# A hybrid decoder layer on one core: sample attention's value products one element later, the output projection begun inside the last element, input weights by columns

## The diff under test

- The first block of w_in is loaded in four slices of 128 columns, the first behind three x tiles. The first projection unit runs its first half of the tokens, then the last two x tiles are transposed, then the second half.
- The value products of element b move into the turn of element b + 1, between key transposes 1 and 2; the combining product moves behind all key transposes. ScalarE and VectorE follow (VectorE's scaling is now `normalised`).
- In the last element, halves of the first tile of the output projection run between value products and transposes, in banks 3 and 4; the two halves of w_out have semaphores of their own; the later tiles use the other pair of banks.
- The last prompt tile's squares, norm and transposes move from ahead of the first element into its turn. ScalarE's and VectorE's loops over elements are unrolled.

```diff
@@ -336,21 +337,28 @@
         def _(sp):
-            for t in range(NT - 1):
-                sp.dma_start(x[:, t, :], A["x_prompt"][0, t * P:(t + 1) * P, :]).then_inc(s_x[t], 16)
-            sp.dma_start(x[0:TS, NT - 1, :], A["x_sample"].rearrange("b s d -> (b s) d")).then_inc(s_x[NT - 1], 16)
-            for n, c in enumerate(ORDER):
+            def load_x(t):
+                if t < NT - 1:
+                    sp.dma_start(x[:, t, :], A["x_prompt"][0, t * P:(t + 1) * P, :]).then_inc(s_x[t], 16)
+                else:
+                    sp.dma_start(x[0:TS, t, :], A["x_sample"].rearrange("b s d -> (b s) d")).then_inc(s_x[t], 16)
+
+            def load_w(n, cols, done):
+                src = w_in[:, ORDER[n] * W:(ORDER[n] + 1) * W].rearrange("(k p) n -> p k n", p=P)
+                sp.dma_start(win[n % 2][:, :, cols], src[:, :, cols]).then_inc(done, 16)
+
+            for t in range(FIRST_X):
+                load_x(t)
+            load_w(0, slice(0, P), s_win0)
+            for t in range(FIRST_X, NT):
+                load_x(t)
+            for m in range(1, 4):
+                load_w(0, slice(m * P, (m + 1) * P), s_win[0])
+            for n in range(1, len(ORDER)):
                 if n >= 2:
                     sp.wait_ge(s_pj, [4, 8, 20][n - 2])
-                src = w_in[:, c * W:(c + 1) * W].rearrange("(k p) n -> p k n", p=P)
-                if n == 0:
-
-                    sp.dma_start(win[0][:, 0:KD // 2, :], src[:, 0:KD // 2, :]).then_inc(s_win0, 16)
-                    src, at = src[:, KD // 2:, :], KD // 2
-                else:
-                    at = 0
-                sp.dma_start(win[n % 2][:, at:, :], src).then_inc(s_win[n % 2], 16)
+                load_w(n, slice(0, W), s_win[n % 2])
             ck = A["cache_k"][0].rearrange("n s h d -> (n s) (h d)")
...
@@ -547,12 +555,14 @@
             values(0, lambda: q.wait_ge(s_ends, 1))
-            for i in range(NT - 1):
-                if i == 2:
-
-                    values(1, lambda: q.wait_ge(s_pj, 33))
+            def row_scale(i):
                 q.wait_ge(s_var, i + 1)
                 g.tensor_tensor(ss, ss, nhalf[:, 0:NH], ALU.pow).then_inc(s_rs, 1)
+
+            row_scale(0)
+            row_scale(1)
+            values(1, lambda: q.wait_ge(s_pj, 33))
+            row_scale(2)
             q.wait_ge(s_endc, 1)
...
@@ -586,10 +596,11 @@
             query(1)
+            row_scale(NT - 2)
+            query(2)
             for b in range(3, NB):
                 values(b, lambda: q.wait_ge(s_pvs, b - 2))
-                query(b - 1)
-            query(NB - 1)
+                query(b)
             for t in range(NT):
...
@@ -680,18 +691,18 @@
             pe.wait_ge(s_cst, 1)
-            for t in range(NT):
+            def x_transpose(t):
                 pe.wait_ge(s_x[t], 16)
                 for half in range(2):
-                    n = 2 * t + half
-                    if n >= 2:
+                    if t:
                         pe.wait_ge(s_xe[half], t)
                     for kk in range(4):
                         k = 4 * half + kk
                         last = tr(ps[:, 4 + half, kk * P:kk * P + rows(t)], x[0:rows(t), t, k * P:(k + 1) * P], ident[0:rows(t), 0:rows(t)])
                     last.then_inc(s_xtp, 1)
-            for h in range(2):
-                pe.wait_ge(s_xe[h], NT)
+
+            for t in range(FIRST_X):
+                x_transpose(t)
             unit = [0]
...
@@ -711,14 +722,27 @@
                 if n:
-                    pe.wait_ge(s_win[n % 2], 16 * (n // 2 + 1))
+                    pe.wait_ge(s_win[n % 2], 16 * (n // 2 + 1) + (0 if n % 2 else 32))
                 if c != V_:
                     for m in range(4):
                         b = bank_free()
-                        for k in range(KD):
-                            if n == 0 and m == 0 and k % (KD // 2) == 0:
-
-                                pe.wait_ge((s_win0, s_win[0])[k // (KD // 2)], 16)
+                        if n == 0 and m == 0:
+
+                            for h in range(2):
+                                if h == 0:
+                                    pe.wait_ge(s_win0, 16)
+                                    for half in range(2):
+                                        pe.wait_ge(s_xe[half], FIRST_X)
+                                else:
+                                    for t in range(FIRST_X, NT):
+                                        x_transpose(t)
+                                    for half in range(2):
+                                        pe.wait_ge(s_xe[half], NT)
+                                for k in range(KD):
+                                    last = mm(ps[:, b + h, 0:HALF], win[0][:, k, 0:P], xT[:, k, h * HALF:(h + 1) * HALF], start=k == 0, stop=k == KD - 1)
+                        if n == 0 and m == 1:
+                            pe.wait_ge(s_win[0], 48)
+                        for k in range(KD if n or m else 0):
                             for h in range(2):
...
@@ -866,17 +890,19 @@
                 last.then_inc(s_ptp, 1)
-            def sample_values(b, u, k0, k1):
-                if k0 == 0:
-                    pe.wait_ge(s_vin[b % 3], 16 * NPG * (b // 3 + 1))
-                    pe.wait_ge(s_pta, 2 * b + 2)
-                    pe.wait_ge(s_ptd, b + 1)
-                for kt in range(k0, k1):
+            def sample_values(b, u):
+                pe.wait_ge(s_vin[b % 3], 16 * NPG * (b // 3 + 1))
+                pe.wait_ge(s_pta, 2 * b + 2)
+                pe.wait_ge(s_ptd, b + 1)
+                if b:
+                    pe.wait_ge(s_oct, b)
+                else:
+                    pe.wait_ge(s_oe, NT - 1)
+                for kt in range(9):
                     for h in range(NH):
                         v = vpages[b % 3][kt][:, h * P:(h + 1) * P] if kt < 8 else vn[:, NT - 1, h * P:(h + 1) * P]
                         last = mm(ps[32 * h:32 * h + 32, 7, 0:P], pT[:, kt, 32 * h:32 * h + 32], v, start=kt == 0, stop=kt == 8)
-                if k1 == 9:
-                    last.then_inc(s_pvs, 1)
+                last.then_inc(s_pvs, 1)
             def combine(b, u):
...
@@ -887,37 +913,53 @@
             def sample(b, u, first=False, last=False):
+                if not last:
+                    keys_transpose(b + 1, 1 - u, 0)
+                    keys_transpose(b + 1, 1 - u, 1)
                 if not first:
-                    combine(b - 1, 1 - u)
+                    sample_values(b - 1, 1 - u)
                 if not last:
-                    for g in range(4):
-                        keys_transpose(b + 1, 1 - u, g)
+                    keys_transpose(b + 1, 1 - u, 2)
+                    keys_transpose(b + 1, 1 - u, 3)
                 probs_transpose(b, u, 0)
                 probs_transpose(b, u, 1)
                 if not last:
-                    keys_transpose(b + 1, 1 - u, 4)
-                    keys_transpose(b + 1, 1 - u, 5)
+                    for g in range(4, NPG):
+                        keys_transpose(b + 1, 1 - u, g)
                 probs_transpose(b, u, 2)
-                if not last:
-                    keys_transpose(b + 1, 1 - u, 6)
-                sample_values(b, u, 0, 5)
-                if not last:
-                    keys_transpose(b + 1, 1 - u, 7)
-                sample_values(b, u, 5, 9)
+                if first:
+                    o_transpose(pe, NT - 2)
+                else:
+                    combine(b - 1, 1 - u)
                 if not last:
                     sample_scores(b + 1)
             for g in range(NPG):
                 keys_transpose(0, 0, g, True)
-            o_transpose(pe, NT - 2)
             pe.wait_ge(s_dc, 2)
             sample_scores(0)
-            pe.wait_ge(s_oe, NT - 1)
             sample(0, 0, first=True)
             for b in range(1, NB - 1):
                 sample(b, b % 2)
-            sample(NB - 1, 1, last=True)
-            combine(NB - 1, 1)
+            def first_tile(half):
+
+                ks = range(KD // 2 * half, KD // 2 * (half + 1))
+                pe.wait_ge(s_wo[half], 16)
+                for h in range(2):
+                    for k in ks:
+                        last = mm(ps[:, 3 + h, :], cat[:, k, 0:P], wout[:, k, h * W:(h + 1) * W], start=k == 0, stop=k == KD - 1)
+                return last
+
+            sample_values(NB - 2, 0)
+            pe.wait_ge(s_glm, 1)
+            first_tile(0)
+            probs_transpose(NB - 1, 1, 0)
+            probs_transpose(NB - 1, 1, 1)
+            combine(NB - 2, 0)
+            probs_transpose(NB - 1, 1, 2)
+            first_tile(1).then_inc(s_op, 1)
+            sample_values(NB - 1, 1)
+
             def squares():
...
@@ -948,15 +987,18 @@
                 last.then_inc(s_lgt, 1)
-            for t in range(NT):
+            for t in range(1, NT):
                 if t >= 2:
                     pe.wait_ge(s_opr, t - 1)
+                at = 2 * ((t - 1) % 2)
```

(68 more changed lines are left out.)

## What the kernel has to compute

```python
# one layer; D=1024, 512 prompt tokens, 8 sample elements x 8 tokens, 1024 cached keys in 8 pages of 128
def _attn_sample(q, k_new, v_new, k_past, v_past, lam):
    scale = QK_DIM ** -0.5
    s_past = jnp.einsum('bqhmd,bkhmd->bhmqk', q, k_past).astype(F32) * scale
    s_new = jnp.einsum('bqhmd,bkhmd->bhmqk', q, k_new).astype(F32) * scale
    s_new = jnp.where(causal, s_new, -jnp.inf)
    w = _diff_weights(jnp.concatenate([s_past, s_new], axis=-1), lam)   # softmax of map 0 - lam * map 1
    return (jnp.einsum('bhqk,bkhv->bqhv', w[..., :P], v_past.astype(F32))
            + jnp.einsum('bhqk,bkhv->bqhv', w[..., P:], v_new.astype(F32)))
...
q, k, v, xl, gl = _split_proj(xp, w_in[l])                              # x @ w_in, 1024 x 2560
o = _head_rmsnorm(_attn_prompt(q, k, v, lam), subln_g[l], lam_init)
y_lru, h_last, cbuf = _recurrent_branch(xl, gl, ...)                    # conv, gated recurrence, gelu gate
xp = _layer_norm(DEEPNORM_ALPHA * xp + _merge(o, y_lru, w_out[l]), ln1_g[l], ln1_b[l])
...                                                                     # the same for xs with _attn_sample
f = _hier_moe(tok, ...)                                                 # top-1 group, top-2 of 32 experts of width 256
xp = _layer_norm(DEEPNORM_ALPHA * xp + f[:n_p].reshape(xp.shape), ln2_g[l], ln2_b[l])
```

## The kernel as it stood

| | |
|---|---|
| median of 3 runs | 723.55 us (723.52 to 724.85) |
| the profiled execution | 721.78 us, span 720.1 us |
| TensorE (PE) busy | 619.7 us, 86% |
| VectorE (DVE) busy | 267.2 us, 37% |
| ScalarE (ACT) busy | 158.9 us, 22% |
| DMA | 186.93 MB, mean 260 GB/s |

### Profiler output for the unedited kernel

One profiled execution on the slowest core, in us unless ns is written; L12 is line 12 of the kernel. 1 busy time (PEld: TensorE's weight loads), 2 busy tenths in 40 slices (PEclk: granted clock), 3 DMA queues, 4 the chain that ended last, 5 costly groups with the idle time before them and its releaser, 6 DMA issues.

```text
span 720.1 us, 11046 instructions
## 1 busy us (share of the span) xinstructions
PE 619.7 (86%) x3948; PEld 398.0 (55%) x3948; DVE 267.2 (37%) x566; ACT 158.9 (22%) x322; POOL 106.5 (15%) x189
## 2 busy tenths in 40 slices
PE   5999999997996798997999888989989877677684
PEld 4777676455665566664455545665656543444331
DVE  1462259227554545552633673110111011000257
ACT  2000451134336434331000101111111111111122
POOL 6000000012102633400000002211212111020000
PEclk9999999998999899999999889999999999999987
DMA  9421301238006499960792695999999999999673
GB/s 295 155 69 49 116 1 60 87 127 326 1 1 239 151 367 374 378 263 1 297 405 114 240 423 192 398 416 414 415 417 414 418 419 416 415 418 416 265 285 126
DMA packets 54031, 186.93 MB, mean 260 GB/s; under 512 B 10611, under 2 KB 10611, under 8 KB 45282
## 3 DMA queue, kind: packets, MB, share of 16 engines
q1 hardware_dynamic: 37968, 151.27, 53.7%
q0 software_dynamic: 11328, 29.01, 10.8%
q10 hardware_dynamic: 4690, 6.07, 2.3%
HBM read 176.80 MB, written 18.42 MB: 271 GB/s over the span
## 4 chain that ended last, share of the span: by engine, by line
PE 58%; SPq 18%; DMA 7%; DVE 6%; issue 5%; ACT 4%; DVEq 0%; ACTq 0%; POOLq 0%
PE ps L723 13%; PE ps L957 8%; SPq L390 6%; SPq L394 6%; PE ps L1032 6%; PE ps L772 4%; SPq L391 4%; PE ps L737 4%; PE ps L1055 4%; DMA arena<-in_w_down_e_dram 3%; PE ps L877 3%; PE ps L844 2%; PE ps L856 2%; DMA arena<-in_w_in_dram 2%; ACT arena L1180 1%
## 5 line engine op out<-in xcount | busy, mean ns | idle before, releaser
L1032 PE MATMUL ps<-arena 128*64 128x256 f32 x1088 | 122.5, 380 | 17.3 <-DMA arena<-in_w_up_e_dram 16.4
L1032 PEld LDWEIGHTS ps<-arena 128*64 128x64 f32 x1088 | 87.8, 137 | 56.7 <-DMA arena<-in_w_up_e_dram 18.1
L723 PE MATMUL ps<-arena 128*128 128x288 f32 x384 | 95.5, 412 | 3.4 <-DMA arena<-in_w_in_dram 3.3
L723 PEld LDWEIGHTS ps<-arena 128*128 128x128 f32 x384 | 73.8, 193 | 24.4 <-issue 3.9
L1753 DVE TENSOR_TENSOR arena<-ps,arena 128x128 f32<-128x128 f32 x34 | 9.9, 291 | 203.4 <-ACT arena L1307 203.4
L1055 PE MATMUL ps<-arena 128*64 128x512 f32 x272 | 62.1, 597 | 23.2 <-DMA arena<-in_w_down_e_dram 10.9
L957 PE MATMUL ps<-arena 128*128 128x512 f32 x128 | 56.2, 594 | 0.0
L1055 PEld LDWEIGHTS ps<-arena 128*64 128x64 f32 x272 | 21.5, 136 | 52.9 <-issue 52.9
L844 PE MATMUL ps<-arena 128*128 128x128 f32 x256 | 39.8, 292 | 11.2 <-DVE arena L1533 6.4
L531 POOL DMA_DIRECT2D arena<-in_cache_v_dram x64 | 34.5, 539 | 67.4 <-PE ps L877 31.1
L636 POOL DMA_INDIRECT y_rows<-arena x17 | 17.2, 1012 | 170.8 <-ACT arena L1314 154.3
(11 more groups left out here) (319 smaller groups left out, 753.9 us busy)
## 6 DMA issues: line engine op xcount, KB each, us to landing
arena<-in_w_gate_e_dram SPq DMA_DIRECT2D x34, 1024.0 KB, 16.6
arena<-in_w_up_e_dram SPq DMA_DIRECT2D x34, 1024.0 KB, 23.4
arena<-in_w_down_e_dram SPq DMA_DIRECT2D x34, 1024.0 KB, 24.5
arena<-in_cache_k_dram SPq DMA_DIRECT2D x64, 256.0 KB, 6.2
arena<-in_cache_v_dram POOLq DMA_DIRECT2D x64, 256.0 KB, 7.1
arena<-in_w_in_dram SPq DMA_DIRECT2D x4, 2048.0 KB, 8.5
arena<-in_w_out_dram SPq DMA_DIRECT2D x2, 2048.0 KB, 10.3
x_rows<-arena ACTq DMA_DIRECT2D x8, 512.0 KB, 6.4
```

The source lines that it names most:

```text
L723: last = mm(ps[:, b + h, 0:HALF], win[n % 2][:, k, m * P:(m + 1) * P], xT[:, k, h * HALF:(h + 1) * HALF], start=k == 0, stop=k == KD - 1)
L1032: last = mm(ps[fh * 64:fh * 64 + 64, u, 0:256], xTm[:, k, u * CAP:(u + 1) * CAP], gu[:, :, k, fh * P:(fh + 1) * P], start=k == 0, stop=k = ...
```

## Measured

The edit saved 1.2% of the run time.

The change makes the kernel faster: 715.69 us median (712.14 to 717.24, four runs) against 724.2 us (723.52 to 725.04, four runs), a ratio of 0.9875 with a 95% interval of 0.9833 to 0.9917. A second comparison gave 0.9902 (0.987 to 0.9935). The forecast was 713.0 us. The profiled execution took 716.85 us, its span is 715.2 us against 720.1 us, so this one execution shows 4.9 of the 8.5 us.

A forecast was written before the change was run, and what follows sets the result against it. The prediction took TensorE to bound the kernel at the start and through sample attention and output projection. Its terms summed to -11.5 us, with 1 us kept back for new waits on copies: 713.0 us, between 707.5 and 719.0.

The forecast's parts named there:

- TensorE sets the end, also ahead of the weight stream of the experts: Before the expert stage, which lives on weight loads: what TensorE gains there should reach the kernel's end; no size of its own.
- Start, -3 us: First projection unit: starts near 11 instead of 15.56 us, two transposed tiles slide in, second unit about 3 us earlier.
- The last norm out of the turn, -1.5 us: Turn into the sample attention: key transposes wait up to 2.6 us for VectorE; moving the last norm's squares saves 1.5 us.
- Elements, -2.5 us: Seven sample attention elements: value products fill about 1 us of key-transpose waits each, about half given back; -2.5 us over seven.
- Last element, -4.5 us: Last attention element: value products and half the first projection tile fill waits of 2.8 and 1.2 us; -4.5 us.
- The strongest way to the other side: Start and elements: slices at half rate eat the start's gain, elements grow about 1.2 us; about 726 us; slower given 0.04.

## Afterwards

### Why the time came out as forecast, and which term did not

The kernel went from 724.2 to 715.69 us, where 713.0 us (707.5 to 719.0) was forecast. The direction and the size were right. The main cause is the new order of the sample attention, with the value products one element later: alone (with the last prompt tile's norm moved, the old start, and no projection tile inside the last element) it took 714.85 us where the kernel before took 723.68 us (ratio 0.9887, 0.9851 to 0.9923). Its trace shows 6.2 us of this between the first scores and the second projection tile. The new start alone gave 5.7 us by the runs (716.87 against 722.54 us), of which the start itself accounts for 3.3 us in the trace. The projection tile inside the last element took back about 7 us: without it there, the kernel took 708.6 us.

- **TensorE sets the end, also ahead of the weight stream of the experts.** Right. With the start alone the kernel took 716.87 against 722.54 us; the first expert pair of the change starts 6.7 us earlier and the last down products of the experts 6.1 us earlier (672.04 against 678.18 us). Of that, 1.2 us are lost in the final combination, where the first eight records took 6.54 instead of 5.41 us, behind a wait of 4.9 instead of 2.9 us.
- **Start, -3 us.** Right in mechanism; it measured 4.2 us in the profile of the change and 3.3 us in that of the start alone. The narrow slices came slower, 245 against 341 GB/s from 10 to 20 us, but TensorE waited only for the first of them (0.8 us). The Trainium skill, page "DMA: Bandwidth & Descriptors", section "Specifications", gives 512 B as the smallest transfer that reaches the line rate. The two rates here speak against it for loads of this kind.
- **The last norm out of the turn, -1.5 us.** With the norm put back the kernel took 715.86 us, which can't be told from the change; the traces give 0.7 to 1.8 us. What it takes away is partly paid again. TensorE waits 1.3 us for the same norm inside the first element. And 20 key transposes of the turn (the stretch between the prompt and the sample attention) had taken 4.91 us at a granted clock of 0.50 of full speed, where 16 now take 2.64 us, but the scores of element 1 then took 3.63 us at 0.60 instead of 2.16 us.
- **Elements, -2.5 us.** The forecast read 1 us of waits for key copies in each element and took half of it as won. It had counted the turn's waits of 2.6 and 2.2 us among them; without these it was 0.8 us. An element fell from 11.20 to 10.48 us, so five of them gave 3.6 us, and the reason was wrong. Most waits of the key transposes went, but the scores got a new wait of 0.74 us in each element, which ends 0.2 us after the last key copy, and idle time stayed at 1.0 us. TensorE's busy time fell from 10.19 to 9.52 us. The value products now run as one row of 72 records in 2.17 us instead of 1.30 + 1.08 us for 40 and 32, and key transposes in rows of eight take 1.04 to 1.09 us where two rows of four took 0.66 us each. These lengths overlap at their ends; from start to start the value products took 2.11 us against 1.23 + 1.01 us, and eight transposes 0.9 us against twice 0.59 us, so each cut costs 0.1 to 0.3 us. These are readings of the two traces; no run changed the cuts alone.
- **Last element, -4.5 us.** This is the term that failed. The forecast filled the waits of the last element with value products and the first projection tile. At its own place it held: the second projection tile starts 15.9 us earlier and the scores of element 7 start 11.5 us earlier, which leaves 4.4 us. (With the tile behind the attention 1.7 us of this is left, of which 1.1 us is that the last 72 value records took 2.17 instead of 3.31 us; these had run at a granted clock of 0.66, behind the 2.8 us wait for the exponential.) But the forecast closed the sum there. The two halves of the tile are 14 us of products, so the attention's last value products end at 333.1 us, and at 321.7 us with the tile behind. Behind them VectorE must norm the sample rows, compute 17 constants (344.56 to 348.0 us) and norm tile 0; that chain ends at 354.1 us, after 21 us. Before, TensorE had 28 us of projection products to do meanwhile, now it had 14.6 us left and then waited 6.4 us. Its next transposes and products took 10.8 us (1.97 + 8.79) instead of 8.1 us (1.04 + 7.03): the granted clock was 0.50 from 354 to 358 us and 1.00 from 360 us on, after TensorE had stood idle, that is, the start of the stretch ran at 1.2 instead of 2.4 GHz. The Trainium skill, page "TensorE: Matmul & The Clock Gate", section "What's actually happening", says that the array drops to the lower level once it has idled; the trace agrees. With the tile put whole behind the attention the kernel took 708.6 us, 7.1 us less than with the change: the 6.4 us wait and 2.7 us of slow products went, and 2.0 us of waits came back. With the constants alone moved into VectorE's idle time it took 709.86 us, and the wait was 2.99 us.
- **Why the sum still came out.** The new start and the shorter elements gave more than their terms, the tile inside the last element took back what it gave and more, and the two errors nearly cancelled. That the direction was right follows from the mechanism; that the point came within 3 us is in part luck.
- **The strongest way to the other side**, slow slices and elements 1.2 us longer, did not come. The slices were slower and did no harm, and the new wait for the last key copy stayed at 0.74 us.

What stays open is the spread. The kernel before ranged from 719.09 to 725.67 us over the three comparisons. In the profiles the granted clock from 160 to 180 us was anywhere from 0.83 to 1.00, also between kernels with the same code up to there (0.83 with the change, 1.00 with only the later constants moved), so single profiles differ by some 2 to 3 us for reasons that no run here isolates.

### What to carry to other kernels

When work is slid into an engine's wait, add up how much later the result behind it becomes ready, and follow the other engine that needs this result to the next point where they meet: here, filling 2 us of waits with 14 us of products moved a 21 us VectorE chain onto the path and cost about 7 us. Work with no consumer nearby, like constants, belongs in that engine's idle time before such a chain. And look at the busy time of split groups, not only at the waits between them: in the traces of this kernel instructions of one kind were 0.1 to 0.3 us cheaper for each cut that went, though no run tried the cuts alone. Short waits can also cost more than their length, when the granted clock falls behind them, so read how long the same instructions take behind a wait and elsewhere.

### What the runs showed of the hardware that was not expected

- Four transposes of 128x128 in a row took 0.66 us and eight took 1.04 to 1.09 us, at a granted clock of 1.00; 72 value records took 2.17 us in one row, and 2.38 us as 40 and 32.
- While w_in came in rows of 512 B, the DMA engines moved 245 GB/s in the stretch from 10 to 20 us, and 341 GB/s with rows of 2 KB, with the DMA engines' share over 1.0 in both.
- After a wait of 6.45 us eight transposes took 1.97 us and 16 records of 128x512 took 8.79 us; after a wait of 2.99 us the same took 1.09 and 7.03 us.
- The length of the one wait ahead does not tell it: in the kernel before, 20 transposes behind a wait of 2.56 us took 4.91 us (granted clock 0.50 from 238 to 244 us), with a wait of 2.20 us just before it, and 72 value records took 3.31 us (0.66 from 330.5 to 334 us) behind waits of 2.81, 0.24 and 0.40 us.
